# Loads spread out over the program, and a query tile's key tiles in the order full, context, full, context, halves

## The chip, the cores and the metric

One Trainium2 chip, eight cores. Each core runs the same program on its own sample of the batch and its own copy of the weights; no core talks to another. The time is device microseconds of the slowest core. The engines of a core are PE (TensorE, matmuls), DVE (VectorE), ACT (ScalarE), POOL (GpSimd) and SP (SyncE, which here only issues transfers). POOL also issues transfers: those that convert f32 to bf16 on the way. They go through a software queue (q0), SP's through a hardware queue (q1), and both are served by the same 16 DMA engines.

## The reference

Per sample: 4096 latent tokens of 1024 values on a 64-wide grid, 256 context tokens. One layer.

```
hx = modulate(rmsnorm(x), sh1, sc1); hc = the same for ctx      # sh1 .. g2 = silu(c) @ w_ada + b_ada
q, k, v, rq, rk, rv, rg, ga, gb = split(hx @ w_in)
o_na  = softmax([q.k_window + bias, q.k_ctx]) @ [v_window, v_ctx]  # 8 heads of 64, window 8 x 16
o_ret = bidirectional retention in chunks of 128 (rope on rq, rk), 4 heads, started from the context's states
x += g1 * ((sigmoid(ga) * (o_na @ w_proj_na) + sigmoid(gb) * (norm(o_ret)*silu(rg) @ w_proj_ret)) @ w_out)
x += g2 * (silu(a) * val) @ w_down      # a, val = split(conv3(modulate(rmsnorm(x)) @ w_up))
y = rmsnorm(x)
```

The softmax is a plain exponential sum: the order in which a query tile's keys are taken doesn't change what is summed.

## The kernel before, in words

Every engine runs its own instruction list, written out by hand, and waits on semaphores. The lists run through four parts.

**Start** (sp0, pool0, pe0, act0, dve0): three tiles of 128 tokens are normalised and transposed, PE multiplies the modulation's first 2048 columns (w_ada through `t_wa`), and POOL issues the first 3584 columns of w_in as seven pieces of 512 columns (`t_w1k`, `t_w1v`, ...).

**Stage 1** (sp1, pe1, act1, dve1, pool1) runs in slots: in each slot PE does one projection group of eight matmuls (`pe1_group`, L946 and L954; kinds k, v, q, rq, rk, r0, r1) and whatever tables put there: `x_at` (transposes of token tile m, L964), `q_at`, `o_at`, `s_at` (the retention's forward state), `ad_at`, and `pair_at` (attention). A block of 512 tokens takes 28 slots; block n begins at slot 12 + 28n (`slot0`). Each of 32 query tiles has five pairs of units, one after the other in five slots: two of context keys (c, 128 keys each), two of full key tiles (f) and one of halves (h). For every pair PE writes scores into one of three banks (L1036, L1031), then for f and h DVE adds the bias into `t_T` (L1208), ACT takes the exponential (L785; from the bank itself for c), and PE multiplies by v (L1071, L1067). A bank is free again when DVE's addition (f, h) or ACT's exponential (c) is done.

Beside it, DVE gathers the remaining 4096 columns of the modulation, 128 pieces of w_ada (`t_war`, three buffers, about three pieces in four slots): SP issues piece n + 3 when DVE has done piece n (L696), and DVE adds it to `t_aacc` (L1137), in line between its other work. SP also loads the x tiles (L627; tile m + 2 into the buffer that ACT's scaling of an earlier tile, L771, sets free), the rope table, and stores kr, vr, qr, krT, sf, hxT. ACT squares a tile (`act1_sq`) seven slots before its transpose, POOL makes its factor (`pool1_rs`, L1282 and L1284) five before, ACT scales it one before. POOL issues 60 conversions of later weights from DRAM to DRAM (`pool1_wb`, L1348), one in three slots from slot 30 on. SP's and POOL's lists are in order: what stands behind a wait waits too.

**Stage 2** (retention output, gates, projections, `order2`), and **stage 5**, the ConvFFN: 110 steps F of 16 matmuls on w_up pairs (L2088), in two sweeps of 8 blocks with 11 steps each, the first half of w_up in `wu0`, the second half in `wu1`, and in the second sweep the down projection (L2119) with `wd`. POOL loads wu1 in six pieces and wd in two (`pool5_wu`, L2238 and L2242). PE waits for all eight before step F = 88. Of `h2b` (the input of a block) SP issues the next block's load when PE has left the buffer.

## Time and profile before

| | us |
|---|---|
| three runs shown: median (lowest, highest) | 2445.0 (2396.3, 2552.1) |
| the profiled execution | 2390.64 |
| its span, slowest core (core 5) | 2389.1 |
| all cores' spans | 2372.1 to 2389.1 |

1.5 us of the profiled execution lie outside the span. In the page's busy line PE has 2265.0 us, so 124 us of the span PE does nothing; the other engines have 41 to 59% of the span. The chain that ended last is PE for 83% of its length.

| stretch, us | PE busy | DMA share |
|---|---|---|
| 0 to 57, start | 37.9 of 57 | 0.98 |
| 57 to 740, stage 1 | 606.6 of 683 | 0.74 |
| 790 to 1380, stage 2 | 590.0 of 590 | 0.40 |
| 1550 to 1600, stage 5 | 42.2 of 50 | 1.12 |
| 1848 to 2380, stage 5, second sweep | 532.0 of 532 | 0.26 |

A DMA share of 1 means that all 16 engines have a transfer in hand; it can read over 1 as packets overlap. The granted clock (PEclk) of 1.00 is 2.4 GHz and 0.5 would be 1.2 GHz; a value between is a stretch that had both.

### The profile page before, as it was taken

What the parts mean: (1) busy time and instruction counts of PE and PEld (TensorE: products, weight loads), DVE (VectorE), ACT (ScalarE), POOL (GpSimd) and SP (SyncE); (2) the same over time, 40 slices, a digit from 0 to 9 for tenths busy, and PEclk for the clock granted to TensorE, in tenths of its full rate; (3) what the DMA queues carried; (4) which work ended last, traced back from release to release, by engine and by line L of the source; (5) the groups of instructions that cost most, each with busy time, mean ns of one, the idle gap of its engine ahead of it and who ended that gap; (6) DMA issues with size and microseconds to landing.
All of it is one profiled execution on the core that took longest, in us unless ns stands there. A gap on an engine that the chain in (4) does not pass through costs nothing.

```text
span 2389.1 us, 49325 instructions; the slowest of 8 cores (2372.1 to 2389.1 us)
## 1 busy us (share of the span) xinstructions
PE 2265.0 (95%) x15770; PEld 1293.0 (54%) x15770; DVE 1418.5 (59%) x2943; ACT 1084.7 (45%) x1658; POOL 987.0 (41%) x1582
## 2 busy tenths in 40 slices
PE   6888998998987999999999998989999999999998
PEld 2444544554555777777777774434444444444443
DVE  1367767776775455555555546767778445554462
ACT  3355655665666333333333334555656223432241
POOL 1133223322223665556556544534434334433433
PEclk9999999999997999999999999999999999999999
DMA  9987677777738444443443362996342312233112
GB/s 255 212 176 151 164 175 171 167 173 168 172 120 251 121 121 128 126 118 111 127 135 108 89 197 82 130 156 99 63 101 77 113 62 87 78 113 113 53 60 97
DMA packets 286460, 311.64 MB, mean 130 GB/s; under 512 B 108592, under 2 KB 236608, under 8 KB 284736
## 3 DMA queue, kind: packets, MB, share of 16 engines
q1 hardware_dynamic: 260624, 272.30, 40.0%
q0 software_dynamic: 25584, 36.18, 11.8%
q8 instruction: 133, 2.18, 0.4%
q14 instruction: 119, 0.97, 0.2%
HBM read 244.65 MB, written 112.47 MB: 149 GB/s over the span
## 4 chain that ended last, share of the span: by engine, by line
PE 83%; DMA 5%; DVE 3%; issue 3%; ACT 3%; SPq 2%; POOL 1%; DVEq 0%; ACTq 0%; POOLq 0%
PE psum_all L2088 24%; PE psum_all L2119 13%; PE psum_all L1652 9%; PE psum_all L954 9%; PE psum_all L1665 5%; PE psum_all L1715 5%; PE psum_all L1674 4%; PE psum_all L946 4%; DMA t_war<-w_ada 3%; PE psum_all L1661 2%; DMA t_h2b<-hx2T 2%; PE psum_all L467 1%; PE psum_all L1036 1%; DVE t_rtmp L1185 1%; DVE t_T L1208 1%
## 5 line engine op out<-in xcount | busy, mean ns | idle before, releaser
L2088 PE MATMUL psum_all<-t_h2b,t_wu 128*128 128x512 bf16 x2816 | 611.2, 380 | 7.8 <-DMA t_h2b<-hx2T 7.8
L2088 PEld LDWEIGHTS psum_all<-t_h2b,t_wu 128*128 128x128 bf16 x2816 | 275.7, 98 | 340.7 <-issue 10.2
L2140 ACT ACTIVATE t_ct<-psum_all,t_cv 128x512 f32<-128x512 f32 x352 | 271.5, 777 | 241.6 <-PE psum_all L2088 235.4
L2186 DVE SCALAR_TENSOR_TENSOR t_ct<-psum_all,t_cv,t_ct 128x512 f32<-128x512 f32 x352 | 259.9, 747 | 126.0 <-ACT t_ct L2140 126.0
L2193 DVE SCALAR_TENSOR_TENSOR t_ct<-psum_all,t_cv,t_ct 128x512 f32<-128x512 f32 x352 | 246.5, 742 | 0.0
L1652 PE MATMUL psum_all<-t_hx,t_wg 128*128 128x256 bf16 x1792 | 213.9, 273 | 0.0
L1772 ACT ACTIVATE t_th<-psum_all 128x512 f32<-128x512 f32 x128 | 76.4, 597 | 295.2 <-PE psum_all L1652 295.2
L1652 PEld LDWEIGHTS psum_all<-t_hx,t_wg 128*128 128x128 bf16 x1792 | 174.1, 98 | 25.6
L1872 DVE SCALAR_TENSOR_TENSOR t_m<-t_th,psum_all 128x512 f32<-128x512 f32 x128 | 87.9, 687 | 167.9 <-PE psum_all L1665 165.9
L785 ACT ACTIVATE t_PT<-t_T 128x512 bf16<-128x512 f32 (+1 forms) x192 | 114.5, 612 | 120.6 <-DVE t_T L1208 117.3
L2119 PE MATMUL psum_all<-t_wd,t_hTlo 128*128 128x512 bf16 x704 | 162.4, 379 | 0.0
L2119 PE MATMUL psum_all<-t_wd,t_hTB 128*128 128x512 bf16 x704 | 162.4, 379 | 0.0
L2271 POOL TENSOR_TENSOR t_hTA<-t_ct 128x512 bf16<-128x512 f32 (+1 forms) x88 | 96.0, 1091 | 156.3 <-ACT t_ct L2146 155.8
L2151 ACT ACTIVATE t_junk<-t_x 128x1024 bf16<-128x1024 f32 x32 | 33.8, 1056 | 269.5 <-POOL t_x L2293 269.5
L1957 POOL TENSOR_TENSOR t_mT<-t_m 128x256 bf16<-128x256 f32 x128 | 93.1, 727 | 149.2 <-DVE t_m L1872 149.2
L1295 POOL TENSOR_TENSOR t_qkr<-t_rtmp 128x256 bf16<-128x256 f32 x64 | 48.2, 753 | 255.7 <-DVE t_rtmp L1185 255.6
L1208 DVE TENSOR_TENSOR t_T<-psum_all,t_btab 128x256 f32<-128x256 f32 (+2 forms) x272 | 124.4, 511 | 31.4 <-PE psum_all L1036 18.6
L2293 POOL TENSOR_TENSOR t_x<-t_tmp,t_x1b 128x512 f32<-128x512 f32 x64 | 80.9, 1264 | 149.6 <-DVE t_tmp L2203 149.6
L954 PE MATMUL psum_all<-t_w1r,t_hx 128*128 128x512 bf16 x544 | 128.6, 380 | 4.5 <-DVE t_hx L1124 2.4
L1665 PE MATMUL psum_all<-t_oretT,t_wpr 128*128 128x256 bf16 x1024 | 132.7, 273 | 0.0
L1715 PE MATMUL psum_all<-t_wo,t_mT 128*128 128x512 bf16 x512 | 115.9, 379 | 3.6 <-DVE t_h L1892 3.6
L2146 ACT ACTIVATE t_ct<-t_ct 128x512 f32<-128x512 f32 (+1 forms) x176 | 109.3, 621 | 19.5 <-DVE t_ct L2193 19.5
(196 smaller groups left out, 3854.3 us busy)
## 6 DMA issues: line engine op xcount, KB each, us to landing
t_xt<-x SPq DMA_DIRECT2D x61, 512.0 KB, 5.3
t_war<-w_ada SPq DMA_DIRECT2D x128, 128.0 KB, 3.9
x<-t_x SPq DMA_DIRECT2D x32, 512.0 KB, 3.9
t_h2b<-hx2T SPq DMA_DIRECT2D x16, 1024.0 KB, 12.2
t_x1b<-x SPq DMA_DIRECT2D x32, 512.0 KB, 4.4
y<-t_x SPq DMA_DIRECT2D x32, 512.0 KB, 2.9
t_hTlo<-hT_lo SPq DMA_DIRECT2D x8, 1408.0 KB, 9.8
hT_lo<-t_hTA SPq DMA_DIRECT2D x6, 1408.0 KB, 13.7
```

Of the source, the lines that this page charges most:

```text
L785: w.e.activation(PT_all[:, u % 4, c0:c1], src, AF.Exp).then_inc(S1["a_P"].sem, 1)
L954: i = w.e.matmul(pb[:, :], tok, w1[kind][:, ko, :], start=(ko == 0), stop=(ko == 7))
L1208: i = w.e.tensor_tensor(Tv[:, :, ra - r0:rb - r0, :], Sv[:, :, ra - r0:rb - r0, :], btab[:, tt // 3, e0:e0 + rb - ra, e:8:2, :].rearrange( ...
L1652: i = w.e.matmul(pb[:, half * 256:(half + 1) * 256], wg[:, k, half * 1024 + fc * 128:half * 1024 + (fc + 1) * 128], hb[:, k, :], start=(k ...
L1665: i = w.e.matmul(pb[:, 256:512], wpr[:, k, fsl], oretT[:, B % 2, k, :], start=(k == 0), stop=(k == 7))
L1715: k = w.e.matmul(pb[:, :], mT[:, B % 2, fc, col2(i)], wo[:, fc, nh * 512:(nh + 1) * 512], start=(fc == 0), stop=(fc == 7))
L2088: i = w.e.matmul(banks[RB[(N2 + u) % 6]][:, 0:FB], wu[:, k, part * 1408 + fp * 128:part * 1408 + (fp + 1) * 128], h2b_r[q % 2][:, k, :], s ...
L2119: i = w.e.matmul(banks[4 + nh][:, :], src, wd[:, fp, nh * 512:(nh + 1) * 512], start=(fp == 0), stop=(fp == 21))
L2140: w.e.activation(ct_all[:, F % 3, part, 0:FB], banks[RB[(N2 + u) % 6]][:, 0:FB], AF.Identity, scale=cw[:, fch, 2:3], bias=cbias[:, fch:fch ...
L2146: w.e.activation(ct_all[:, F % 3, 0, lo:FB + 2], ct_all[:, F % 3, 0, lo:FB + 2], AF.Silu).then_inc(S5["a_si"].sem, 1)
L2186: w.e.scalar_tensor_tensor(ct[:, 1:FB + 1], pu[:, 0:FB], cw[:, fch, 1:2], ct[:, 1:FB + 1], ALU.mult, ALU.add).then_inc(S5["v_c1"].sem, 1)
L2193: w.e.scalar_tensor_tensor(ct[:, 2:FB + 2], pu[:, 0:FB], cw[:, fch, 0:1], ct[:, 2:FB + 2], ALU.mult, ALU.add).then_inc(S5["v_c2"].sem, 1)
```

## The change

It touches only when things are issued, the size of some transfers, and the order of pairs. What is computed stays.

```diff
-    w1 = {kind: T("t_w1" + kind, [128, 8, 512], BF16) for kind in ("r1", "k", "v", "q", "rq", "rk", "r0")}
+    w1rq = T("t_w1rq", [128, 8, 512], BF16)
+    w1kv = T("t_w1kv", [128, 8, 1024], BF16)
+    w1q = T("t_w1q", [128, 8, 512], BF16)
+    w1r = T("t_w1r", [128, 8, 1536], BF16)
...
-        for kind in ("k", "v", "rk", "r0", "r1", "q", "rq"):
...
+        for piece, dst, c0, n in (("kv", w1kv, 512, 1024), ("r", w1r, 2048, 1536), ("q", w1q, 0, 512), ("rq", w1rq, 1536, 512)):
+            w.e.dma_start(out=dst[:, :, :], in_=w_in_d[:, c0:c0 + n].rearrange("(k p) n -> p k n", p=128)
+                          ).then_inc(w1_ld[piece].sem, 16)
...
-            for j_, (kind, g_) in enumerate((("c", 0), ("c", 1), ("f", 0), ("f", 4), ("h", None))):
+            for j_, (kind, g_) in enumerate((("f", 0), ("c", 0), ("f", 4), ("c", 1), ("h", None))):
...
-        x_at[i_ if n_ == 0 else 25 + 4 * i_ if n_ == 1 else slot0(n_ - 1) + 7 * i_] = m
+        x_at[i_ - 1 if n_ == 0 else 25 + 4 * i_ if n_ == 1 else slot0(n_ - 1) + 7 * i_] = m
...
-    ACT_HX = (1, 3, 5)
+    ACT_HX = (1, 4)
...
-            m = x_at.get(s + 1, 0)
-            if 5 <= m < 32:
-                sp1_x(w, m + 2)
             if s == 42:
                 for n in range(3):
                     sp1_war(w, n)
+            for n in ad_slot.get(s - 1, ()):
+                if n + 3 < 128:
+                    sp1_war(w, n + 3)
+            if 5 <= x_at.get(s + 1, 0) < 11:
+                sp1_x(w, x_at[s + 1] + 2)
+            if 11 <= x_at.get(s - 1, 0) < 32:
+                sp1_x(w, x_at[s - 1] + 2)
...
-            for n in ad_slot.get(s - 1, ()):
-                if n + 3 < 128:
-                    sp1_war(w, n + 3)
...
-            if s + 7 in x_at:
+            if s + 4 in x_at and x_at[s + 4] < 11:
+                act1_sq(w, x_at[s + 4])
+            if s + 7 in x_at and x_at[s + 7] >= 11:
                 act1_sq(w, x_at[s + 7])
...
-            if s % 3 == 0 and 30 <= s < 30 + 180:
-                pool1_wb(w, s // 3 - 10)
+            if 66 <= s < 210 and (s - 66) * 5 % 12 < 5:
+                pool1_wb(w, (s - 66) * 5 // 12)
...
-            if s + 5 in x_at:
+            if s + 3 in x_at and 6 <= x_at[s + 3] < 11:
+                pool1_rs(w, x_at[s + 3])
+            if s + 5 in x_at and x_at[s + 5] >= 11:
                 pool1_rs(w, x_at[s + 5])
...
     def pool2_kz(w, j):
         K2_ok(w, j)
+        w.wait_ge(S1["p_ip"], NS)
...
-            if 11 <= F < 19:
-                pool5_wu(w, F - 11)
+            if 14 <= F < 86 and F % 9 == 5:
+                pool5_wu(w, F // 9 - 1)
```

The bias table's load (3328 KB) also becomes two loads of half the size, each with its own semaphore; the matmuls read the merged pieces at a column offset; and the first scaling of tiles 4 and 5 is written with the new slots.

What moves, engine by engine. SP's list at the end of a block of stage 1 (`t_war` is the modulation's piece, `t_xt` the x tile, hxT the block's store of 1024 KB), before:

```order
L639 DMA hxT<-t_hx 128x8x512
L696 DMA t_war<-w_ada 128x256
L658 DMA vr<-t_vrs 128x1024
L691 DMA sf<-t_Sfb 128x1024
L696 DMA t_war<-w_ada 128x256
L627 DMA t_xt<-x 128x1024
L632 DMA t_rope<-rope 128x256
```

and with the change:

```order
L643 DMA hxT<-t_hx 128x8x512
L700 DMA t_war<-w_ada 128x256 x2
L662 DMA vr<-t_vrs 128x1024
L695 DMA sf<-t_Sfb 128x1024
L700 DMA t_war<-w_ada 128x256
L636 DMA t_rope<-rope 128x256
L656 DMA kr<-t_qkr 128x512
L668 DMA qr<-t_qkT 128x4x128
L670 DMA krT<-t_qkT 128x4x128
L700 DMA t_war<-w_ada 128x256
L631 DMA t_xt<-x 128x1024
```

Between hxT's store and the x tile's load stood four transfers; now there are ten, four of them the modulation's pieces.

PE's list at the first query tile of block 0 (kctx are context keys, kring the keys of a block; 128x128 are c and f pairs, 128x64 is h), before, with the attention rows and the projection groups between them:

```order
L1036 MATMUL psum_all<-t_qring_65,t_kctx 128x128 x8
L946 MATMUL psum_all<-t_hx,t_w1k 128x512 x8
L972 MATMUL psum_all<-sb_identb,t_qkr 128x128 x8
L1036 MATMUL psum_all<-t_qring_65,t_kctx 128x128 x8
L946 MATMUL psum_all<-t_hx,t_w1k 128x512 x8
L1071 MATMUL psum_all<-t_vctx,t_PT 128x65 x8
L1036 MATMUL psum_all<-t_qring_65,t_kring_67 128x128 x8
L946 MATMUL psum_all<-t_hx,t_w1k 128x512 x8
L992 MATMUL psum_all<-t_vrs,t_Kzf 128x256 x2
L1071 MATMUL psum_all<-t_vctx,t_PT 128x65 x8
L1036 MATMUL psum_all<-t_qring_65,t_kring_67 128x128 x8
```

and with the change:

```order
L1044 MATMUL psum_all<-t_qring_62,t_kring_64 128x128 x8
L954 MATMUL psum_all<-t_hx,t_w1kv 128x512 x8
L980 MATMUL psum_all<-sb_identb,t_qkr 128x128 x8
L1044 MATMUL psum_all<-t_qring_62,t_kctx 128x128 x8
L954 MATMUL psum_all<-t_hx,t_w1kv 128x512 x8
L1079 MATMUL psum_all<-t_vring,t_PT 128x65 x8
L1044 MATMUL psum_all<-t_qring_62,t_kring_64 128x128 x8
L954 MATMUL psum_all<-t_hx,t_w1kv 128x512 x8
L1000 MATMUL psum_all<-t_vrs,t_Kzf 128x256 x2
L1079 MATMUL psum_all<-t_vctx,t_PT 128x65 x8
L1044 MATMUL psum_all<-t_qring_62,t_kctx 128x128 x8
```

The two full tiles no longer follow each other; one context pair stands between them.

POOL's list in stage 5 (`t_wd` is one half of w_down, `t_hTA` the product of a step F), before:

```order
L2271 TENSOR_TENSOR t_hTA<-t_ct 128x512
L2242 DMA t_wd<-w_down 128x22x512
L2254 COPY t_ct<-t_cs 128x2x2
L2261 COPY t_cs<-t_ct 128x2 x2
L2271 TENSOR_TENSOR t_hTA<-t_ct 128x512
L2242 DMA t_wd<-w_down 128x22x512
L2254 COPY t_ct<-t_cs 128x2x2
```

and with the change, the place of the last piece:

```order
L2282 TENSOR_TENSOR t_hTA<-t_ct 128x512
L2265 COPY t_ct<-t_cs 128x2x2
L2282 TENSOR_TENSOR t_hTA<-t_ct 128x513
L2253 DMA t_wd<-w_down 128x22x512
L2265 COPY t_ct<-t_cs 128x2x2
L2282 TENSOR_TENSOR t_hTA<-t_ct 128x513
```

The last piece stood at F = 18 and stands at F = 77, the first step of block 7 of the first sweep (its rows are 513 wide).

## Rows read from the trace of the kernel before

**Rows 1.** The page: busy us, share of the span, instructions.

```profile
PE 2265.0 (95%) x15770; PEld 1293.0 (54%) x15770; DVE 1418.5 (59%) x2943; ACT 1084.7 (45%) x1658; POOL 987.0 (41%) x1582
```

**Rows 2.** Windows: length, busy PE PEld DVE ACT POOL, clock, DMA share, GB/s.

```profile
57.00:740.00 683.00, 606.62 (x5638) 329.30 (x5639) 461.56 (x1140) 406.28 (x674) 192.67 (x291) 0.96 0.74 173
...
330.00:340.00 10.00, 10.00 (x73) 4.92 (x71) 4.59 (x16) 6.67 (x12) 0.19 (x2) 0.77 0.20 40
...
400.00:410.00 10.00, 4.98 (x29) 2.79 (x30) 2.73 (x6) 3.50 (x6) 0.00 (x0) 0.66 0.97 265
...
570.00:580.00 10.00, 10.00 (x84) 5.29 (x83) 5.67 (x16) 6.03 (x9) 0.00 (x0) 0.83 0.33 103
```

**Rows 3.** Timeline, PE, first groups: start, us, what [idle before <-releaser].

```profile
57.76 3.57 PE L946 MATMUL psum_all<-t_hx,t_w1k 128*128 128x256 bf16 x16 [3.81 <-ACT t_hx L1111]
...
71.01 1.23 PE L946 MATMUL psum_all<-t_hx,t_w1k 128*128 128x512 bf16 x4 [3.18 <-ACT t_hx L1111]
```

**Rows 4.** Timeline, ACT, slots before block 1.

```profile
137.92 1.06 ACT L766 ACTIVATE t_xn<-t_xt 128x1024 bf16<-128x1024 f32 x1 [4.14 <-DMA t_xt<-x]
```

**Rows 5.** Timeline, ACT and PE, first slots with the modulation.

```profile
171.90 1.04 ACT L835 CAST t_Sfb<-t_Sf 128x1024 bf16<-128x1024 f32 x1 [5.22 <-DMA sf<-t_Sfb]
...
174.73 1.01 PE L964 MATMUL psum_all<-sb_identb,t_xn 128*128 128x128 bf16 x8 [4.57 <-ACT t_xn L771]
```

**Rows 6.** Timeline, PE, four block ends of stage 1.

```profile
222.96 0.40 PE L1036 MATMUL psum_all<-t_qring,t_kring 64*128 64x128 bf16 x8 [1.90 <-DVE t_T L1208]
...
328.44 0.61 PE L1031 MATMUL psum_all<-t_qring,t_kring 64*128 64x64 bf16 x16 [3.71 <-DVE t_T L1208]
...
405.02 0.98 PE L1002 MATMUL psum_all<-sb_smalls,t_aacc 128*128 128x1 f32 x4 [6.51 <-DVE t_aacc L1137]
...
568.30 0.61 PE L1036 MATMUL psum_all<-t_qring,t_kring 64*128 64x128 bf16 x8 [6.65 <-DVE t_T L1208]
```

**Rows 7.** Timeline, the block end at 560: POOL, SP, DVE.

```profile
553.18 1.65 POOL L1348 DMA_DIRECT2D wub<-w_up  x3
...
554.53 9.92 SPq L696 DMA_DIRECT2D t_war<-w_ada  x1
...
567.07 0.48 DVE L1137 SCALAR_TENSOR_TENSOR t_aacc<-t_war,sb_cst,t_aacc 128x256 f32<-128x256 f32 x1 [7.75 <-DMA t_war<-w_ada]
```

**Rows 8.** Timeline, PE, stage 5, step 33.

```profile
1580.87 19.30 PE L2088 MATMUL psum_all<-t_h2b,t_wu 128*128 128x512 bf16 x82 [7.81 <-DMA t_h2b<-hx2T]
```

**Rows 9.** w_in piece v: its issue, POOL timeline; then KB, us to landing.

```profile
17.75 0.88 POOL L438 DMA_DIRECT2D t_w1v<-w_in  x1
...
t_w1v<-w_in POOLq DMA_DIRECT2D x1, 1024.0 KB, 39.5
```

**Rows 10.** DMA queues in 235:620: packets, MB, share of 16 engines.

```profile
q0 software_dynamic: 4145, 12.89, 24.7%
```

**Rows 11.** Timeline, DVE, the additions of a full pair.

```profile
379.61 1.28 DVE L1208 TENSOR_TENSOR t_T<-psum_all,t_btab 128x512 f32<-128x512 f32 x2
```

**Rows 12.** Waits of PE in 57:760: us in total, times, longest.

```profile
PE psum_all L954 <- DVE t_rtmp L1185: 7.8, 14, 0.9
```

**Rows 13.** The chain of waits in order of time: start, us, what.

```profile
1580.87 267.50 PE psum_all L2088 x1232
...
1886.36 37.99 PE psum_all L2088 x176
```

**Rows 14.** Timeline, POOL, step 77.

```profile
1742.98 1.10 POOL L2271 TENSOR_TENSOR t_hTA<-t_ct 128x513 bf16<-128x513 f32 x1 [3.84 <-ACT t_ct L2146]
```

**Rows 15.** DMA in 1523.5:1526, nearly all of it the software queue.

```profile
DMA packets 363, 0.38 MB, mean 152 GB/s; under 512 B 0, under 2 KB 362, under 8 KB 362
```

**Rows 16.** Transfers issued in 1527:1531, in 1531.5:1535, in 1733:1740: KB, landing.

```profile
t_wd<-w_down POOLq DMA_DIRECT2D x1, 2816.0 KB, 79.8
...
t_wd<-w_down POOLq DMA_DIRECT2D x1, 2816.0 KB, 96.5
...
t_h2b<-hx2T SPq DMA_DIRECT2D x1, 1024.0 KB, 14.2
```

More of the change, by code:

```diff
@@ L735, in sp1 @@
                 w.wait_ge(S0["row_a"], 2)
-                w.e.dma_start(out=btab[:, :, :, :, :].rearrange("p t e h q -> p (t e h q)"), in_=rpbg_d[:, :]
-                              ).then_inc(S1["btab_ld"].sem, 16)
+                for ct in range(2):
+                    w.e.dma_start(out=btab[:, ct, :, :, :].rearrange("p e h q -> p (e h q)"),
+                                  in_=rpbg_d[:, ct * NE * 128:(ct + 1) * NE * 128]).then_inc(btab_ld[ct].sem, 16)
             kind, n, t = groups[s - 2] if 2 <= s < NS + 2 else (None, 0, 0)
@@ L939, in pe1_group @@
         pb = banks[ring_bank(("g", s))]
-        w.wait_ge(w1_ld[kind], 16)
+        piece, w1, c0 = W1OF[kind]
+        w.wait_ge(w1_ld[piece], 16)
         hx_done(w, 1 if n == 8 else 4 * n + 5)
@@ L945, in pe1_group @@
             for ko in range(8):
-                i = w.e.matmul(pb[:, 0:ntok], w1[kind][:, ko, t * 128:(t + 1) * 128], hx[:, ko, 0:ntok], start=(ko == 0), stop=(ko == 7))
+                i = w.e.matmul(pb[:, 0:ntok], w1[:, ko, c0 + t * 128:c0 + (t + 1) * 128], hx[:, ko, 0:ntok], start=(ko == 0), stop=(ko == 7))
         else:
```

19 lines of the change are left out of this document (9 added, 10 removed).

## The prediction

> **What bounds the kernel now.** I read the page's busy line first: PE is at work for 2265.0 us [rows 1], everything else under 60% of the span. So PE's list sets the end, and the change, which neither adds nor removes a matmul, can only move the 124 us in which PE stands and the stretches in which it runs at a lowered clock. The windows say where: in 57 to 740 PE works 606.6 of 683 us, at a mean granted clock of 0.96 [rows 2]. That is 76 us of standing and, at 4% of 606.6, some 24 us of slow matmuls. Stage 2 and the second sweep of stage 5 have none. Then the timeline of PE alone, and for each stop its releaser, then the releaser's releaser.
>
> Four kinds of stop show. (a) At the start PE waits 3.18 us before block 0 for ACT's modulation of a tile [rows 3]. (b) Around 130 and 170, ACT is held by transfers: 4.14 us by an x tile just issued [rows 4], 5.22 us by a store of sf, after which the scaled tile is late and PE stands 4.57 us [rows 5]. (c) At ends of blocks PE stands 1.90, 3.71, 6.51 and 6.65 us for DVE [rows 6], 18.8 us together. At the last one DVE itself had stood 7.75 us for a `t_war` piece; SP needed 9.92 us to issue a piece, just after POOL had issued three weight conversions in one go [rows 7]. The matmuls behind such a stop run slow: clock 0.77 over 10 us, 0.66 over 4.98 and 0.83 over 10 [rows 2], that is 2.3 + 1.7 + 1.7 = 5.7 us. (d) In stage 5, PE stands 7.81 us at step F = 33 for the block input `h2b` [rows 8], which shared the DMA engines with all eight weight loads issued at F = 11 to 18.
>
> **Start.** Seven pieces of w_in become four. POOL's list loses three issues; nobody waits for POOL there. Key matmuls now wait for k and v together. Piece v was issued at 17.75 and landed after 39.5, at 57.25 [rows 9]; PE's first key group waits for ACT until 57.76 [rows 3]. The cover is thus half a microsecond. I price it at nothing, between a gain of nothing and a loss of 7 us (had the merged piece the time of the next one). Tiles 3 to 5 are transposed one slot earlier, and ACT makes the input of tile 4 while DVE makes 3 and 5, instead of ACT making 3 and 5 one after the other. ACT's scaling of tile 5 still stands behind a modulation. Of the 3.18 us I take 1, between 0 and 3.2.
>
> **Early tiles.** Tiles 6 to 10 are squared 4 slots before their transpose, not 7. The load is issued as before, so it gets three slots more and the 4.14 us of ACT go. What is late next is POOL's factor, which now follows one slot behind the square. For PE I take 2, between 0 and 4.1.
>
> **Weight conversions out of slots 30 to 65.** Twelve of 60 fell there. With fewer transfers in hand around 170 the store of sf should land in time. I take all of (b)'s 4.6 us, and 1.4 us of clock behind it as an estimate from the 1.7 behind a stop of 6.5: 6 in all (0 to 6; the rest of the path is three `t_war` issues at slot 42, which stay).
>
> **x loads behind the modulation pieces, from tile 13 on.** Each comes two slots later and behind `t_war`. SP no longer waits for ACT there, and 512 KB leave the place where hxT's store, the pieces and the conversions meet. The load still has six slots before its square, so it costs nothing. The price of the place itself isn't in the trace: it lies between nothing, and all of (c), 18.8 + 5.7 = 24.5 us. Against it stands the denser conversion: one in 2.4 slots instead of one in 3. The software queue holds 24.7% of the engines in 235 to 620 [rows 10]; a quarter more is 6 points on a share near 0.73, and its bursts stay, since POOL's list still stands behind its waits. I take the two short stops as gone (5.6 us, and 2.3 of clock), the two long ones as halved (6.6, and 1.7), and 4 back for the density: 12, between -12 (the stops grow by half) and 24.5.
>
> **Order of pairs.** No instruction is added. A full pair costs DVE 1.28 us of additions [rows 11], before in three slots in a row (full, full, halves) on top of evacuations, state and modulation; DVE falls behind, and PE waits for a bank: 7.8 us in 14 waits of 0.5 or so at rope groups [rows 12]. With a context pair between, DVE catches up. The new wait: a full pair's bank is now freed by ACT's exponential of a context pair, and that exponential stands behind the one of the full pair before it, which waits for DVE. I take 3, between -5 and 8.
>
> **The added wait on POOL** (all projection groups done, before the retention's scaled keys): behind it stand the rest of POOL's joining steps. PE wants that product only after the last tile's transposes have been copied, several microseconds after the last group. Nothing, down to -1.
>
> **Stage 5.** The pieces go to steps 14, 23, ... 77. The stop at 33 goes: 7.8 us, and the slow matmuls behind it: 77 steps took 267.50 us, at 37.99 per 11 they need 265.9 [rows 13], so 1.6 more. 9.4 in all. But the last half of w_down is now issued behind step 77's product, at 1742.98 + 1.10 = 1744.1 [rows 14], and PE wants it at step 88, at 1580.87 + 267.50 - 2 x 37.99 = 1772.4: 28.3 us. Alone, the software queue moved 152 GB/s [rows 15], so 2.88 MB need 19 us. With the h2b load issued just before, which landed after 14.2 us [rows 16], and the block's store beside it, some 10 us of work are ahead: 29 to 31 us, a stop of about 2. Ends: no stop, and a landing like the 79.8 and 96.5 us of the two halves before [rows 16], which had six pieces ahead of them and are the farther rows. I take 2: 7 net.
>
> By the Trainium skill (DMA: Bandwidth & Descriptors, "Anatomy of one DMA") a software transfer costs about 2 us and its bytes at 436 GB/s, by which the half (5.8 MB read) would land in 15 us and the sum would gain 2 us more; the trace says 152 GB/s [rows 15], and no run here yet shows this half alone.
>
> **Sum.** 1 + 2 + 6 + 12 + 3 + 7 = 31 us off the profiled execution's 2390.6: 2359.6. The three runs shown lie 5.7 us (lowest) to 161 above that execution and their median 54; a run of the change that compares with the lowest would show about 2365. That is 1.3% less, within 2%.
>
> **Rivals.**
> 1. *The block ends stay.* The landing of `t_war` is set by POOL's bursts, hxT's store and the denser conversions, and not by the x load. For it: the 9.92 us issue follows three conversions. Against: 512 KB are four of its pieces. Then (c) gives 0 and the sum is 19: 2372, shown about 2377. If the density wins, -12 instead: 2384. The same page ("Queues, rings and completion order") has each DMA engine take turns between queue rows packet by packet, so software transfers would cost `t_war` their turns wherever SP's list puts it; that would be this rival.
> 2. *Nearly all goes.* Pairs and loads together leave DVE never late: 3 + 4 + 6 + 24.5 + 8 + 9.4 = 55, 2336, shown 2341; over 2%, which is 48 us.
> 3. *Slower: the last half of w_down.* If it lands as late as the two halves did, 96.5 us after issue, PE stands 96.5 - 28.3 = 68 us before step 88, with the rest gaining 31 + 2 - 0: 2390.6 - 33 + 68 = 2426, shown 2431. It decides from a landing of 28.3 + 33 = 61 us on. Against it: those halves were the seventh and eighth of eight, with 5.5 MB ahead.
> 4. *Nothing moves*: other waits of equal length take each place. 2390, shown 2396.
>
> **Chances.** Forecast (gains of 20 to 45 us) 0.49; rival 1, 0.25; rival 2, 0.12; rival 3, 0.08; rival 4, 0.06. Within 2%, about what runs of this kernel can tell from no change, lie the forecast, rivals 1 and 4, and half of rival 3 (it is over 2% slower from a landing of 109 us on, or sooner if the block ends grow too): 0.84. Faster by over 2%: 0.12. Slower: 0.04. The range goes from rival 2's shown 2341 less 6 for its own spread, to rival 3's 2431, since a median of three runs scattered 161 us above the profiled execution; 2335 to 2431.
>
> **What would show it.** PE's waits in 57 to 740 fall from 76 us to some 55; none over 4 us at block ends; no wait of ACT for sf near 170; DVE's waits for `t_war` under half; SP without long issues. PE's waits for rope evacuations under 4 us. No PE wait at step 33, and a short one, under 7 us, at step 88, released by `t_wd`. The first key group starts before 58.5. Wrong would be: long `t_war` issues as before (rival 1), a stop of tens of microseconds at step 88 (rival 3), or new PE waits for ACT's exponentials.

## The result, and the profile after

The changed kernel takes 2435.9 us in the median of four runs; the kernel before, run beside it on the same chip, 2421.8. The ratio over the comparable runs is 1.016, 95% interval 1.012 to 1.020: **1.6% slower, where 1.3% faster was forecast** (some executions of every kernel here are disturbed, and the ratios leave those out, so a ratio and a quotient of medians differ). The profiled execution took 2433.5 us; its slowest core spans 2431.9 against 2389.1.

The page's busy line, as in [rows 1]:

```profile
PE 2272.1 (93%) x15770; PEld 1294.0 (53%) x15770; DVE 1420.5 (58%) x2951; ACT 1081.1 (44%) x1650; POOL 984.1 (40%) x1579
```

PE does the same 15770 matmuls in 7 us more of busy time. It stands 160 us instead of 124. Windows of stage 1, of a block end and behind stage 5's new stop, columns as in [rows 2]:

```profile
61.00:766.00 705.00, 610.93 (x5638) 330.43 (x5638) 464.24 (x1153) 402.64 (x667) 192.42 (x291) 0.96 0.70 166
...
580.00:590.00 10.00, 4.54 (x40) 2.75 (x39) 2.80 (x8) 1.54 (x3) 0.00 (x0) 0.78 1.00 121
...
1812.00:1822.00 10.00, 10.00 (x34) 3.89 (x33) 3.43 (x5) 2.43 (x4) 0.37 (x2) 0.71 0.94 238
```

The same stretch of work is 22 us longer than in [rows 2] and PE stands 94 us of it, not 76; the clock is 0.96 in both. The slow matmuls at 1812 are new: they follow a stop (below).

For the places of the loss, the first start of a line was read on all eight cores of each execution. Medians of the cores, us; the first column is the first key group, the second stage 2's first `rg` matmul (where stage 1 ends), the third the time from stage 5's first up-matmul to its second down sweep:

```
                 first group  stage 2   sweep 1    span
before                  56.1    713.9     406.8  2383.1
changed kernel          59.1    748.4     410.5  2424.2
```

So 34 of the 41 us are lost before stage 2, 3 of them before the first group. The slowest core alone shows the rest more sharply: core 0 takes 421.3 us for sweep 1, core 5 of before took 405.0.

How much of such a mark is chance can be read where the part up to stage 2 is the same program: stage 2 begins at 713.9 us before, and at 716.0 and 715.6 in experiments 3 and 11; at 729.1 and 726.6 in experiments 10 and 14; at 717.0 and 720.7 in 12 and 15. Differences of 2 to 4 us are thus not shown by one trace.

**Stage 1.** Waits (us in total, times, longest) before, of PE for the bias additions and of DVE for the modulation's pieces:

```profile
PE psum_all L1036 <- DVE t_T L1208: 9.3, 3, 6.6
PE psum_all L1031 <- DVE t_T L1208: 7.3, 9, 3.7
...
DVE t_aacc L1137 <- DMA t_war<-w_ada: 28.7, 12, 7.8
```

and with the change, of PE in 57 to 770, then of DVE, ACT and SyncE's queue; then PE and DVE at the start of one query tile:

```profile
PE psum_all L1044 <- DVE t_T L1216: 42.0, 26, 3.4
PE psum_all L962 <- DVE t_rtmp L1193: 8.1, 14, 0.9
PE psum_all L1010 <- DVE t_aacc L1145: 5.7, 2, 5.5
PE psum_all L1044 <- ACT t_PT L790: 4.1, 6, 1.2
...
DVE t_aacc L1145 <- DMA t_war<-w_ada: 9.6, 4, 5.8
...
ACT t_Sfb L840 <- DMA sf<-t_Sfb: 8.6, 4, 3.4
...
SPq L164 <- DVE t_aacc L1145: 200.9, 82, 7.7
```

```profile
193.49 0.61 PE L972 MATMUL psum_all<-sb_identb,t_xn 128*128 128x128 bf16 x8
194.03 0.40 PE L1044 MATMUL psum_all<-t_qring,t_kring 64*128 64x128 bf16 x8
194.36 1.90 PE L962 MATMUL psum_all<-t_w1r,t_hx 128*128 128x512 bf16 x8
198.06 0.40 PE L1044 MATMUL psum_all<-t_qring,t_kctx 64*128 64x128 bf16 x8 [1.80 <-DVE t_T L1216]
...
194.21 2.65 DVE L1132 TENSOR_SCALAR t_hx<-psum_all,sb_modv 128x128 bf16<-128x128 bf16 x8
196.77 0.47 DVE L1145 SCALAR_TENSOR_TENSOR t_aacc<-t_war,sb_cst,t_aacc 128x256 f32<-128x256 f32 x1
197.16 1.41 DVE L1216 TENSOR_TENSOR t_T<-psum_all,t_btab 128x256 f32<-128x256 f32 x4
```

Read it from below. The transposes of a new tile of x end, so DVE begins to write that tile's input, 2.65 us, and then accumulates a modulation piece. A full pair's scores (`t_kring`) were made just before, and their bias additions stand behind both, from 197.16. The next slot's pair is a context pair (`t_kctx`): PE has three score banks, a pair is two units, so its second unit wants the bank of the full pair's first unit, and PE stands 1.80 us until DVE has emptied it. There are 26 such waits, 42.0 us, all of them in front of a context pair. Before, all waits for `t_T` were 16.6 us in 12. DVE's waits for `t_war` are down from 28.7 us to 9.6 in this line (with the line that begins a sum, L1134 or L1142, the median of the cores goes from 29.6 to 17.4); that was hoped for, and doesn't make up for the new waits. SyncE waits 201 us for DVE's accumulation (85.6 before), now ahead of its stores.

**The block end at 580.** SyncE's queue, PE and DVE, to be held against [rows 7] and the last of [rows 6]:

```profile
572.90 7.70 SPq L631 DMA_DIRECT2D t_xt<-x  x1
580.68 5.33 SPq L700 DMA_DIRECT2D t_war<-w_ada  x1
...
587.27 0.98 PE L1010 MATMUL psum_all<-sb_smalls,t_aacc 128*128 128x1 f32 x4 [5.46 <-DVE t_aacc L1145]
...
586.54 0.48 DVE L1145 SCALAR_TENSOR_TENSOR t_aacc<-t_war,sb_cst,t_aacc 128x256 f32<-128x256 f32 x1 [5.80 <-DMA t_war<-w_ada]
```

Long issues and a stop of 5.5 us are there as before, only the load that takes 7.7 us to issue is now one of x.

**Stage 5.** PE at steps 33 and 88, and the chain of waits:

```profile
1602.22 8.15 PE L2099 MATMUL psum_all<-t_h2b,t_wu 128*128 128x512 bf16 x37 [1.33 <-DMA t_h2b<-hx2T]
...
1811.80 38.48 PE L2099 MATMUL psum_all<-t_h2b,t_wu 128*128 128x512 bf16 x164 [19.49 <-DMA t_wd<-w_down]
```

```profile
1764.84 46.61 DMA t_wd<-w_down
```

The stop of [rows 8] shrank from 7.81 to 1.33 us. In its place PE stands 19.49 us at step 88: the last half of w_down was issued at 1764.8 and landed 46.6 us later.

### The profile page after: what moved, and what is told of

Same layout as the page of the kernel before. It is cut to its first block, busy times and chain, and to the rows that moved or that the text cites. A ratio compares the mean times of both kernels' runs of the same rounds, so it can differ in the third digit from the quotient of the medians.

```text
span 2431.9 us, 49325 instructions; the slowest of 8 cores (2410.4 to 2431.9 us)
## 1 busy us (share of the span) xinstructions
PE 2272.1 (93%) x15770; PEld 1294.0 (53%) x15770; DVE 1420.5 (58%) x2951; ACT 1081.1 (44%) x1650; POOL 984.1 (40%) x1579
## 3 DMA queue, kind: packets, MB, share of 16 engines
q0 software_dynamic: 22464, 36.18, 11.2%
## 4 chain that ended last, share of the span: by engine, by line
PE 80%; DMA 7%; DVE 6%; issue 3%; ACT 1%; SPq 1%; POOL 1%; DVEq 0%; ACTq 0%; POOLq 0%
PE psum_all L2099 22%; PE psum_all L2130 12%; PE psum_all L962 9%; PE psum_all L1662 9%; PE psum_all L1675 5%; PE psum_all L1684 5%; PE psum_all L1725 5%; PE psum_all L954 3%; DVE t_hx L1132 3%; PE psum_all L1671 2%; DMA t_wd<-w_down 2%; DMA t_wa<-w_ada 2%; DMA t_h2b<-hx2T 1%; PE psum_all L1044 1%; PE psum_all L1079 1%
## 5 line engine op out<-in xcount | busy, mean ns | idle before, releaser
L2099 PE MATMUL psum_all<-t_h2b,t_wu 128*128 128x512 bf16 x2816 | 613.8, 381 | 20.8 <-DMA t_wd<-w_down 19.5
L962 PE MATMUL psum_all<-t_w1r,t_hx 128*128 128x512 bf16 x816 | 196.5, 386 | 10.3 <-DVE t_rtmp L1193 8.1
L962 PEld LDWEIGHTS psum_all<-t_w1r,t_hx 128*128 128x128 bf16 x816 | 73.7, 99 | 95.0 <-issue 17.3
## 6 DMA issues: line engine op xcount, KB each, us to landing
t_hTlo<-hT_lo SPq DMA_DIRECT2D x8, 1408.0 KB, 12.6
```

Source lines behind the costliest of these rows:

```text
L962: i = w.e.matmul(pb[:, :], tok, w1[:, ko, c0:c0 + 512], start=(ko == 0), stop=(ko == 7))
L2099: i = w.e.matmul(banks[RB[(N2 + u) % 6]][:, 0:FB], wu[:, k, part * 1408 + fp * 128:part * 1408 + (fp + 1) * 128], h2b_r[q % 2][:, k, :], s ...
```

## The experiments

All ratios are against the kernel before, run in the same call. "Alone" means: the kernel before with that part only.

**1. The order of pairs alone.**

```
-  (("c", 0), ("c", 1), ("f", 0), ("f", 4), ("h", None))
+  (("f", 0), ("c", 0), ("f", 4), ("c", 1), ("h", None))
```

> The kernel before with the new order of pairs (full, context, full, context, halves) and nothing else. Theory A (in the changed kernel a context pair's scores wait for the bank that DVE's bias additions of a full pair still hold: 42.0 us in 26 waits, against 16.6 in 12 before): PE waits again some 40 us for DVE t_T in stage 1, and the kernel is 18 to 27 us slower than before (ratio 1.007 to 1.011). Theory B (the order is neutral; the loss before stage 2 comes from the start, the denser conversions or the moved loads): under 6 us either way (ratio 0.9975 to 1.0025), and the waits for t_T stay near 17 us.

Measured: 1.0117 (1.0074 to 1.0160), some 28 us. Stage 2 begins 27.1 us later (median of the cores). PE's waits, profiled core:

```profile
PE psum_all L1036 <- DVE t_T L1208: 43.6, 27, 3.2
```

Theory A holds.

**2. All but the order of pairs.** Against the changed kernel:

```
-  (("f", 0), ("c", 0), ("f", 4), ("c", 1), ("h", None))
+  (("c", 0), ("c", 1), ("f", 0), ("f", 4), ("h", None))
```

> The changed kernel with the old order of pairs (context, context, full, full, halves). Theory A: 18 to 27 us faster than the changed kernel, whose ratio is 1.016, so a ratio of 1.005 to 1.009; what is left of the loss is stage 5's stop. Theory B: within 6 us of the changed kernel, ratio 1.0135 to 1.0185.

Measured: 1.0072 (1.0048 to 1.0096), as theory A has it, and waits for `t_T` of 6.0 us in the median. But stage 2 still begins 18.6 us later than before, and stage 5's first sweep is no longer than before (406.1 us; a stop of 4.5 to 12.6 us at step 88 stands where the one at step 33 was). So "what is left of the loss is stage 5's stop" was wrong: something else in stage 1 costs as well.

**3. The stage-5 loads spread, alone.**

```
-            if 11 <= F < 19:
-                pool5_wu(w, F - 11)
+            if 14 <= F < 86 and F % 9 == 5:
+                pool5_wu(w, F // 9 - 1)
```

> The kernel before with the weight pieces of stage 5 issued at steps 14, 23, ... 77 and nothing else. Theory A (the last half of w_down lands some 45 us after its issue whatever ran before): the stop at step 33 falls from 7.8 to about 1.3 us, a stop of 19 to 20 us with 4 us of slow matmuls behind it stands before step 88, net 14 to 18 us slower (ratio 1.006 to 1.0075). Theory B (the late landing is a coincidence of this execution): landing in 29 to 35 us, a stop of 1 to 7 us, net 0 to 7 us faster (ratio 0.997 to 1.000).

Measured: 0.9974 (0.9940 to 1.0008). No wait at step 33 on any core, a stop of 0 to 9.1 us at step 88. The time is the one of theory B; the landings are wider than its 29 to 35 us, and no single number. The landings of the last half, us after its issue, by the chains of waits of the eight cores (a dash: not on the core's chain):

```
core               0     1     2     3     4     5     6     7
changed kernel  46.6  46.1  44.7  39.4  32.6  32.8  35.7  34.8
experiment 2    31.6  32.7  32.0  32.4  39.7  35.6  37.9  35.0
experiment 3    36.2  34.0  28.5  32.8  35.8  28.0     -  31.6
```

Some 28 us are available: all of these are later or just at it, and how late depends on the core and the execution. The slowest core sets the time, and in the changed kernel it was one of the unlucky ones.

**4. The merged w_in alone**, with the wait that goes with it on POOL.

```
...
-        for kind in ("k", "v", "rk", "r0", "r1", "q", "rq"):
+        for piece, dst, c0, n in (("kv", w1kv, 512, 1024), ("r", w1r, 2048, 1536), ("q", w1q, 0, 512), ("rq", w1rq, 1536, 512)):
...
+        w.wait_ge(S1["p_ip"], NS)
```

> The kernel before with w_in in four pieces (k and v together, rk, r0 and r1 together) and the wait on POOL that goes with their regions, nothing else. Theory A (software transfers with rows of 2 and 3 KB take more of each DMA engine from t_wa, as in the changed kernel, where the modulation's matmuls stopped 3.17 us for t_wa and ended 4 us later): the first key group starts at 60 to 62 us instead of 57.8, and the kernel is 3 to 6 us slower (ratio 1.001 to 1.0025). Theory B (the late t_wa came from something else): first key group before 58.5, within 2 us.

Measured: 0.9998 (0.9978 to 1.0019), but the trace shows the start as theory A has it. PE, the modulation's matmuls, and the first key group:

```profile
44.83 8.72 PE L470 MATMUL psum_all<-t_wa,sb_cst 128*2 128x512 f32 x16 [2.71 <-DMA t_wa<-w_ada]
...
61.77 0.58 PE L950 MATMUL psum_all<-t_hx,t_w1kv 128*128 128x256 bf16 x2 [3.81 <-ACT t_hx L1115]
```

The last `t_wa` piece lands 39.2 us after its issue instead of 34.9, and the first group starts at 60.0 (median of the cores) instead of 56.1. The time of the slowest core doesn't show these 4 us; the span of the median core does: 2389.9 us, and 2385.1 before.

**5. SyncE's order alone.**

```
-            m = x_at.get(s + 1, 0)
-            if 5 <= m < 32:
-                sp1_x(w, m + 2)
+            for n in ad_slot.get(s - 1, ()):
+                if n + 3 < 128:
+                    sp1_war(w, n + 3)
+            if 5 <= x_at.get(s + 1, 0) < 11:
+                sp1_x(w, x_at[s + 1] + 2)
+            if 11 <= x_at.get(s - 1, 0) < 32:
+                sp1_x(w, x_at[s - 1] + 2)
...
-            for n in ad_slot.get(s - 1, ()):
-                if n + 3 < 128:
-                    sp1_war(w, n + 3)
```

> The kernel before with SyncE's list as in the changed kernel (t_war issues ahead of the slot's stores, x loads of tiles 13 to 33 two slots later and behind t_war) and nothing else. With the old order of pairs the changed kernel still reached stage 2 about 18 us later than before (median of the cores), of which the merged w_in explains some 4 to 6. Theory A (a t_war issue waits for a buffer that DVE's accumulation frees, and now holds SyncE ahead of the stores of sf, vr and hxT; SyncE's waits for t_aacc were 113 us before and 219 in the changed kernel with old pairs; ACT then waits for sf's store, 26.6 against 12.1 us): stage 2 is reached 8 to 14 us later, the kernel is 8 to 14 us slower (ratio 1.003 to 1.006). Theory B (the loss comes from the denser weight conversions or the early tiles): within 3 us, and ACT's wait for sf near 12 us.

Measured: 1.0055 (1.0038 to 1.0071), theory A's ratio, though stage 2 begins only 3.4 us later in the profiled execution, which is within chance. This trace doesn't show where the time goes: PE's waits in stage 1 are 85 us in the median, as before, and cores 4 and 5 have a granted clock of 0.92 in 57 to 720 (0.98 and 0.97 before). What it does show is that the waits changed hands. Medians of the cores: DVE's for `t_war` fell from 29.5 to 16.0 us, PE's for `t_T` from 13.8 to 3.6; ACT's for the store of sf rose from 7.0 to 23.8, and PE stands 8.1 us for ACT's exponentials, 3.2 before. One instance on core 0, SyncE's queue and ACT; between ACT's copy, done at 290.97, and the store's issue at 298.48 SyncE waits for DVE, to issue a piece of `t_war` first:

```profile
295.62 0.33 SPq L696 DMA_DIRECT2D t_war<-w_ada  x1
298.48 1.20 SPq L691 DMA_DIRECT2D sf<-t_Sfb  x1
...
289.94 1.03 ACT L835 CAST t_Sfb<-t_Sf 128x1024 bf16<-128x1024 f32 x1
306.83 1.04 ACT L835 CAST t_Sfb<-t_Sf 128x1024 bf16<-128x1024 f32 x1 [3.07 <-DMA sf<-t_Sfb]
...
SPq L164 <- DVE t_aacc L1137: 7.8, 1, 7.8
```

and one on core 4, where such a wait reaches PE:

```profile
651.90 1.04 ACT L835 CAST t_Sfb<-t_Sf 128x1024 bf16<-128x1024 f32 x1 [4.92 <-DMA sf<-t_Sfb]
...
653.59 0.61 PE L1036 MATMUL psum_all<-t_qring,t_kring 64*128 64x128 bf16 x8 [5.19 <-ACT t_PT L785]
```

**6. The later conversions alone** (slots 66 to 209, five in twelve).

```
-            if s % 3 == 0 and 30 <= s < 30 + 180:
-                pool1_wb(w, s // 3 - 10)
+            if 66 <= s < 210 and (s - 66) * 5 % 12 < 5:
+                pool1_wb(w, (s - 66) * 5 // 12)
```

> The kernel before with the weight conversions at slots 66 to 209, five in twelve, and nothing else. My prediction: 6 us of gain at slots 30 to 65, 4 back for the density: stage 2 reached 2 us sooner. Theory A (conversions move the time little): stage 2 within 3 us. Theory B (density is what cost the changed kernel): 8 to 14 us slower, with stops at block ends grown.

Measured: 1.0049 (1.0034 to 1.0065); stage 2 12.5 us later. DVE and PE:

```profile
DVE t_aacc L1137 <- DMA t_war<-w_ada: 46.2, 13, 11.2
...
PE psum_all L1036 <- DVE t_T L1208: 18.6, 3, 10.1
```

The modulation pieces land late beside the denser conversions, DVE stands for them (44.3 us in the median, 29.5 before), and PE stands for DVE (29.4 us in the median, 13.8 before): theory B.

**7. The early tiles and the halved bias table alone.**

```
-        x_at[i_ if n_ == 0 else 25 + 4 * i_ if n_ == 1 else slot0(n_ - 1) + 7 * i_] = m
+        x_at[i_ - 1 if n_ == 0 else 25 + 4 * i_ if n_ == 1 else slot0(n_ - 1) + 7 * i_] = m
...
-    ACT_HX = (1, 3, 5)
+    ACT_HX = (1, 4)
...
```

> The kernel before with the early tiles as in the changed kernel (transposes of tiles 3 to 5 a slot earlier, ACT making the input of tiles 1 and 4 instead of 1, 3 and 5, tiles 6 to 10 squared 4 slots ahead instead of 7, their factors 3 slots ahead) and the bias table loaded in two halves; nothing else. My prediction: 3 us sooner (0 to 7). Rival (the work is only shifted: DVE makes one input more, where its additions and rotations want it): 0 to 5 us slower to stage 2.

Measured: 1.0001 (0.9981 to 1.0021). Stage 2 begins 3.0 us sooner, which is the prediction's number and also within chance; the median core's span is 0.8 us shorter (2380.8 and 2381.6 us). No gain is shown, and no loss as the rival had it.

**8. The x loads behind, `t_war` where it was**, at the slot's end.

```
-            m = x_at.get(s + 1, 0)
-            if 5 <= m < 32:
-                sp1_x(w, m + 2)
+            if 5 <= x_at.get(s + 1, 0) < 11:
+                sp1_x(w, x_at[s + 1] + 2)
...
             for n in ad_slot.get(s - 1, ()):
                 if n + 3 < 128:
                     sp1_war(w, n + 3)
+            if 11 <= x_at.get(s - 1, 0) < 32:
+                sp1_x(w, x_at[s - 1] + 2)
```

> The kernel before with the x loads of tiles 13 to 33 issued at the end of the slot two later, behind t_war; the t_war issues and all stores stay where they were. Theory A (it is the t_war issue ahead of the stores that costs): stage 2 reached as before or up to 6 us sooner, since SyncE no longer waits for ACT's scaling ahead of the stores (127.7 us in 26 waits before). Theory B (the later x load costs): 5 to 12 us later, like the run with SyncE's whole new order.

Measured: 1.0005 (0.9969 to 1.0042), an interval too wide for 6 us; stage 2 6.4 us sooner, the median core's span 5.2 us shorter (2376.4 and 2381.6), PE's waits for `t_T` 3.7 us in the median, ACT's for sf 9.5: theory A. It has what experiment 5 gained and not what it lost.

It differs from experiment 5 in nothing but the place of the `t_war` issues and of the x loads from tile 13 on: ahead of the stores there, behind them here. That shows in the time from the end of ACT's copy of the state to the issue of its store, over the 31 stores of sf in stage 1 (medians of the cores):

```
                                mean us   over 5 us
before: x loads ahead               1.7      2 of 31
5: both ahead, x loads later        2.0      6 of 31
8: both behind                      0.8      1 of 31
12: both ahead                      2.6      6 of 31
15: the same                        2.7      7 of 31
```

A store is thus issued late where an issue that waits for DVE stands ahead of it. Its way from issue to landing is no longer: 5.3 to 5.8 us before in the median of the stores on cores 0, 2 and 5, 4.9 to 5.6 in experiment 12.

**9. That, and the stage-5 loads at every eighth step from 12 to 68.** To the edit of 8 comes:

```
-            if 11 <= F < 19:
-                pool5_wu(w, F - 11)
+            if 12 <= F < 76 and F % 8 == 4:
+                pool5_wu(w, F // 8 - 1)
```

> The kernel before with the x loads of tiles 13 to 33 issued behind t_war at the slot's end, and the stage-5 weight pieces at steps 12, 20, ... 68 (every eighth), nothing else. Both parts gain if the traces are read rightly: no stop for h2b at step 33 (7 to 9 us with its slow matmuls), no stop for t_wd at step 88 (59 us between the last issue and step 88, more than the 46.6 us of the latest landing seen), stage 2 reached 6 us sooner as in the run with the x loads alone. Expected 11 to 17 us faster than before, ratio 0.993 to 0.9955. If the x loads' 6 us were chance: 7 to 10 us, ratio 0.996 to 0.997.

Measured: 0.9949 (0.9923 to 0.9975), **12 us faster than the kernel before**. Stage 2 begins 4.0 us sooner. No core waits for `t_wd`, and none over 0.6 us for `h2b`; sweep 1 takes 397.2 us, 9.6 less. The second half of w_down took 41.2 us on the profiled core and was in time.

**10. Context first.**

```
-  (("c", 0), ("c", 1), ("f", 0), ("f", 4), ("h", None))
+  (("c", 0), ("f", 0), ("c", 1), ("f", 4), ("h", None))
```

> The kernel before with the pairs in the order context, full, context, full, halves. Theory A (it is the alternation that costs: whatever comes two units behind a full one waits for the bank that DVE's addition frees, so a context pair's scores, free before, now wait): PE waits about 40 us for t_T, 20 to 27 us slower, ratio 1.008 to 1.011. Theory B (it is the first place: the full pair stands in the slot in which DVE writes a tile's input, 2.65 us of modulation ahead of its additions, and the context pair behind it waits): with a context pair first the waits for t_T stay under 20 us and the kernel is within 5 us of before, ratio 0.998 to 1.002.

No ratio came of this one; 14 is the same kernel again. The trace: waits for `t_T` 10.7 us in the median, under 20 as theory B has it, but stage 2 15.2 us later.

**11. The loads at every eighth step, alone**: the second part of experiment 9's edit.

> The kernel before with the stage-5 pieces at steps 12, 20, ... 68 and nothing else. The last half of w_down has some 59 us until step 88, where the changed kernel left 28. Theory A (only the last piece's place was wrong, the spreading itself gains): no stop at 33 and none at 88, 8 to 10 us faster, ratio 0.9955 to 0.997. Theory B (spreading moves the contention to other loads of h2b or to the stores of hT_lo): a new stop of some us elsewhere in the first sweep, gain under 4 us, ratio over 0.998.

Measured: 0.9958 (0.9941 to 0.9976), the time of theory A, and no stop at step 88. Sweep 1 is 6.6 us shorter; four of the cores still wait 2.8 to 5.1 us for `h2b`, which theory A had not.

**12. The `t_war` issues ahead of the stores, x loads as before**: of experiment 5's edit the three lines of `sp1_war`.

> The kernel before with the t_war issues moved from the end of SyncE's slot to its front, ahead of the stores; the x loads stay. It splits the 13 us that SyncE's whole new order cost. Theory A (the hoisted t_war issue, which waits for DVE's accumulation, holds the stores): 8 to 15 us slower, ratio 1.0035 to 1.006, ACT's waits for the store of sf over 18 us. Theory B (it needs the x loads behind it too, or the 13 us came from the start of that run's stage 5): under 4 us, ratio 0.998 to 1.0015.

Again no ratio; 15 is the same kernel. Stage 2 begins 3.1 us later, within chance; ACT's waits for the store of sf are 19.8 us in the median, over 18 as theory A has it.

**13. The conversions at the new density, but from slot 30 on.**

```
+            if 30 <= s < 174 and (s - 30) * 5 % 12 < 5:
+                pool1_wb(w, (s - 30) * 5 // 12)
```

> The kernel before with the weight conversions at the new density, five in twelve slots, but from slot 30 to 173, nothing else. Moved to slots 66 to 209 at this density they cost 0.49%, and stage 2 was reached 12.5 us later. Theory A (density: more conversions beside t_war make its pieces land late, DVE's waits for t_war 39 to 46 us against 29 before, its longest 11 to 14 against 7.8): stage 2 reached 8 to 14 us later, ratio 1.003 to 1.0055, DVE's waits for t_war over 36 us. Theory B (the place: conversions in slots 174 to 209 fall on the last blocks, which were free of them or nearly): within 4 us of before, ratio 0.9985 to 1.0015.

Measured: 1.0059 (1.0034 to 1.0084), stage 2 11.2 us later: the density costs, and between the two places no difference shows. Who is late depends on the place, though. DVE's waits for `t_war` are only 34.2 us in the median, under the 36 expected (29.9 in the line of the accumulation on the profiled core, 28.7 before); here ACT waits for sf, 19.0 us in the median against 7.0 before and 1.3 in experiment 6:

```profile
ACT t_Sfb L835 <- DMA sf<-t_Sfb: 22.8, 4, 11.8
```

**14. Experiment 10 for a time.**

> Pairs in the order context, full, context, full, halves on the kernel before, again, for a time: its first trace showed PE waiting only 10.7 us for t_T (median of the cores, 42.2 with the full pair first) and yet stage 2 reached 15 us later than before. Theory A (the trace is right: half of the cost of the new order is the alternation itself): 12 to 18 us slower, ratio 1.005 to 1.0075. Theory B (that execution was unlucky; without the waits for t_T nothing is lost): within 5 us, ratio 0.998 to 1.002.

Measured: 1.0035 (1.0017 to 1.0052), 8 us, between the two theories; stage 2 12.7 us later, the median core's span 11.8 us longer. With the full pair first the median core's span grew by 28.5. So six to seven tenths of the cost of the new order is its first place, and 8 to 12 us are left. Of that rest the waits show a part. Medians of the cores: PE for `t_vrs` 10.0 us (4.3 before), for ACT's exponentials 7.4 (3.2), for `t_rtmp` 9.3 (7.8); for `t_T` it fell from 13.8 to 9.1. From the slowest core:

```profile
PE psum_all L954 <- DVE t_rtmp L1185: 10.6, 14, 1.1
PE psum_all L954 <- ACT t_vrs L810: 8.0, 7, 1.7
```

**15. Experiment 12 for a time.**

> The t_war issues ahead of the stores, x loads as before, again, for a time. Its first trace reached stage 2 3 us later than before (median of the cores), the whole new SyncE order cost 0.55%. Theory A (the hoist carries the cost): ratio 1.003 to 1.006. Theory B (hoist and later x loads cost only together): ratio 0.999 to 1.002.

Measured: 1.0036 (1.0005 to 1.0067), in theory A's range, but the interval reaches into theory B's. Stage 2 begins 6.8 us later, ACT waits 17.8 us for sf. The median core's span is only 2.8 us longer (2387.4 and 2384.6), where experiment 5 has 13.5 more and experiment 8 5.2 less. That the hoist of `t_war` holds the stores is shown; how much of experiment 5's cost it carries without the later x loads is open.

**16. The changed kernel mended in four places**: the edits of 2, 8 and 9 on it, and the old conversions:

```
-            if 66 <= s < 210 and (s - 66) * 5 % 12 < 5:
-                pool1_wb(w, (s - 66) * 5 // 12)
+            if s % 3 == 0 and 30 <= s < 30 + 180:
+                pool1_wb(w, s // 3 - 10)
```

Its merged w_in, early tiles and later x loads stay.

> The changed kernel with four things mended: old order of pairs, conversions at slots 30 to 209 one in three, t_war issues back at the slot's end with the x loads still behind them, stage-5 pieces at every eighth step from 12 to 68. What stays of the change: w_in in four pieces, the early tiles, the bias table in halves, the later x loads, the spread loads. If the parts add up (0.9998, 1.0001, and 0.9949 for the x loads and the spread together): ratio 0.992 to 0.9975, faster than both kernels. If they don't: nearer to 1, above 0.999.

Measured: 0.9963 (0.9943 to 0.9984), faster than both kernels, though no faster than experiment 9 (0.9949), which leaves out the merged w_in and the early tiles. Its first group starts at 60.8, the mark of the merged w_in, and PE's waits for `t_T` are 4.0 us.

## Why the prediction was wrong

The parts, measured one by one, against the terms of the sum. Gains are positive in the first column; the term of 12 is parted into 16.2 for the stops and 4 back for the density, and the latter set beside the conversions' 6. "us lost" is the ratio less 1, times 2400. The last column is the growth of the median core's span, in the median of the executions behind the ratio; all cores enter into it, and not the slowest alone:

```
part                         predicted gain   measured ratio   us lost   median core
order of pairs                           +3           1.0117       +28         +28.5
x loads and t_war on SyncE              +16           1.0055       +13         +13.5
conversions later, denser                +2           1.0049       +12         +10.5
stage 5                                  +7           0.9974        -6          -6.4
merged w_in                               0           0.9998         0          +4.8
early tiles, start                       +3           1.0001         0          -0.8
sum                                     +31                        +47         +50.1
whole change                            +31           1.0161       +39         +41
```

The sum and the whole agree within the intervals of the parts, in part by luck. Before stage 2 the parts overlap: alone they make it begin 27.1, 3.4, 12.5, 6.2 and -3.0 us later, 46 together, and all at once 34.5. Stage 5 goes the other way: alone it gains 6 us, but in the profiled execution of the changed kernel its first sweep is 3.7 us longer than before in the median of the cores. Without the order of pairs the ratios leave 19 us, and experiment 2 measured 17.

**Order of pairs: wrong in sign, and the largest.** The step that failed is the sentence on the new wait. It looked at what a *full* pair's bank waits for (ACT's exponential of a context pair) and priced that. The bank that counted is the *context* pair's, freed by DVE's addition. Experiment 1 has 42.2 us of such waits in the median, 28 more than before, and is 28 us slower. And "with a context pair between, DVE catches up" took DVE's load as even over a tile's five slots. It is not: the 2.65 us of a tile's input stand in the first slot, where the old order had a context pair that needs no DVE. The range -5 to 8 rested on the waits that existed; this one, 1.6 us in each of 26 tiles, didn't exist before, and its price could be worked out: the tile input, one accumulation and half of the pair's additions must pass (2.65 + 0.47 + 0.7 = 3.8 us), while PE has the scores and one projection group in hand (194.03 to 196.26, 2.2 us); 1.6 us is what is missing. Experiment 14 shows the first place to be most of it. In the 8 to 12 us of the alternation the wait that the prediction did name appears too: PE stands 7.4 us for ACT's exponentials instead of 3.2, and 10.0 instead of 4.3 for ACT's `t_vrs`; the rest is not explained.

**x loads behind `t_war`: half of the step was right.** Moving the x loads did relieve the block ends (experiment 8: waits for `t_T` 13.8 to 3.7 us, stage 2 6.4 us sooner). But the diff also moved the `t_war` issues from the end of the slot to its front, and the prediction spoke of what the x load is moved behind, and not of what `t_war` is moved ahead of: the stores of kr, vr and sf. SyncE's wait for a free `t_war` buffer, 43 times before and 82 now, stands ahead of them. Of 31 stores of sf, 6 are then issued over 5 us after ACT's copy in experiment 5, and 1 in experiment 8. ACT waits 23.8 us for sf there, 9.5 in experiment 8 and 13.4 in the changed kernel. The step put this at nothing; with the gain of the x loads it measured 13 us of loss where 16 of gain stood. How PE's time is lost behind ACT's waits the one trace of experiment 5 doesn't show.

**Density of the conversions: mis-sized.** It was priced at 4 us back against 6 of gain at slots 30 to 65 and the long stops halved. It measured 12 us of loss net, and 14 at the other place (experiment 13). The 4 came from six points more of DMA share, a mean. The cost lies where conversions meet `t_war` and the stores: DVE's longest wait for a piece went from 6.6 to 12.7 us in the median of the cores. The gain at slots 30 to 65 did appear: ACT's first wait for sf in the changed kernel comes at 397. It just weighs little. Rival 1 named this case, with a loss of 12; it had the stops at block ends grow by half, while in experiment 6 the waits for `t_T` doubled, 13.8 to 29.4 us.

**Stage 5: the mechanism right, the landing mis-sized.** The stop at 33 went, 7.81 to 1.33 us. The half lands in 28.0 to 46.6 us, not in 29 to 31, so the stop at 88 is 0 to 19.5 us and not 2 (5.4 to 19.5 in the changed kernel). The estimate added up the work in hand on one core, from one execution. Whether the loads of the other seven cores make the difference no run separates. It said that rival 3 decides from a landing of 61 us; the latest measured, 46.6, is over halfway. By an estimate from the Trainium skill (DMA: Bandwidth & Descriptors, "Anatomy of one DMA"), 2 us and 5.8 MB read at 436 GB/s, the half would land in 15 us; the trace disagrees, at two to three times that.

**Start: the cover of half a microsecond was the wrong one.** The k and v pieces did land in time (kv 38.5 us after 17.49, at 56.0). Late was `t_wa`, which the prediction had not looked at: 39.4 us instead of 34.9 on the profiled cores, so that the modulation and everything behind it comes 4 us later. The term was put at nothing and is a loss of 4 to 5 us; the bound of 7 held. By the Trainium skill (same page, "Queues, rings and completion order") each DMA engine alternates between queue rows a packet at a time; the trace agrees in so far as the software queue moved a little more in fewer, larger packets (in the first 90 us 6.54 MB in 3365, before 6.17 MB in 6109; the hardware queue 14.12 and 14.53 MB) while `t_wa` came later. No run here varied the packet alone, and whether the trace's packets are those of the page is not shown. Of the 3 us priced for the start and the early tiles little is shown: PE's waits in the first block, behind its first group, fell from 6.08 us to 5.80 in experiment 7 and to 4.96 in the changed kernel.

**The signs named ahead.** PE's standing in stage 1 rose from 76 to 94 us (some 55 expected), and one wait over 4 us at a block end stayed, 5.46. PE's waits at rope evacuations stayed (8.1 us, 14 waits; under 4 expected). Long SyncE issues stayed. The first group started at 61.9, not before 58.5. The stop at step 88 is 19.49 us (under 7 expected). Two signs came true: ACT doesn't wait for sf near 170, and DVE's waits for `t_war` fell under half on the slowest core, though not in the median. "New PE waits for ACT's exponentials" was listed as a sign of failure; it came true in experiments 2 and 5 (12.5 and 8.1 us in the median, 3.2 before), and less in the changed kernel itself (6.5), where the waits for DVE outweigh them.

All four rivals had a smaller or another loss: none put 28 us on the pairs. The measured 2435.9 us lie above the range's end of 2431; three causes of +28, +13 and +12, none of which alone leaves it, did that together.

## What to carry to other kernels

When units of work are reordered over a ring of buffers, write down for each slot who frees the buffer that the *new successor* takes, and what that engine does in just that slot; a mean load says nothing. When an issue with a wait is moved in an in-order queue, price what now stands behind it as well as what it now stands behind. And a load that is spread must be costed at its latest landing over all cores, not at one core's: the same loads issued every ninth step, the last at 77, gained nothing certain, and every eighth step, the last at 68, 0.4%.

## What the runs showed of the hardware

- The same 2.88 MB software transfer, issued at the same step, landed in 28.0 to 46.6 us over the cores and three executions, in two of them with the cores of one half of the chip alike: 39.4 to 46.6 on cores 0 to 3 and 32.6 to 35.7 on 4 to 7 in the changed kernel, the other way round in experiment 2 (31.6 to 32.7, and 35.0 to 39.7). In experiment 3 the halves overlap (28.5 to 36.2, and 28.0 to 35.8). Why the halves differ is open.
- The granted clock behind the 19.49 us stop was 0.71 in the first 10 us and 1.00 in the next 10. Full is the level of 2.4 GHz; 0.71 is a mean over a stretch at both levels, the other being 1.2.
- Twelve more software conversions in a stretch of 144 slots, 256 to 352 KB each, cost 12 to 14 us of the kernel, about one each (experiments 6 and 13), though the DMA engines' share there was 0.74 to 0.76 in 235 to 620 us, and 0.73 before.
- A store's own way can be long too: in the instance on core 4 of experiment 5 the store of sf was issued at 638.40 and landed after 13.4 us, behind a 1 MB store of hxT issued at 634.90, where the median of the stores is 5.4 to 6.2 on cores 0, 2 and 5. Whether the queue's order or the transfers' share of the engines does this is not settled.
